# First stage of a decoder trunk: gate and up weights of units 0 and 1 loaded by halves of k, unit 1 computed from split weights, small tables issued later

## The chip, the cores and the metric

One core of one Trainium2 chip runs the whole program; nothing is shared with another core. The metric is the device time of one execution in microseconds, as the median of a few runs. TensorE (PE in the profile) multiplies, VectorE (DVE) and ScalarE (ACT) do the elementwise work, GpSimd (POOL) a little of it, and SyncE (SP) only issues transfers and waits.

## The reference

A trunk of two layers on 256 tokens of width 1024, in float32. Each layer is a sandwich: feed-forward, mixer, feed-forward, each followed by a layer norm of `alpha*x + sub`. The mixer of layer 0 pools over trailing windows, that of layer 1 is a sliding-window attention.

```python
def swiglu(x, w_gate, w_up, w_down):
    h = jax.nn.silu(x @ w_gate) * (x @ w_up)
    return h @ w_down
...
    for i in range(DEPTH):
        x = post_norm(x, 0.5 * swiglu(x, ffn_w_gate[i, 0], ffn_w_up[i, 0], ffn_w_down[i, 0]), ln_g[i, 0], ln_b[i, 0])
        ...
        x = post_norm(x, mix, ln_g[i, 1], ln_b[i, 1])
        x = post_norm(x, 0.5 * swiglu(x, ffn_w_gate[i, 1], ffn_w_up[i, 1], ffn_w_down[i, 1]), ln_g[i, 2], ln_b[i, 2])
```

Gate and up weights are 1024 x 2816, down weights 2816 x 1024. The change touches only the first of the four feed-forwards, and of it the start.

## The kernel before, in words

A feed-forward goes by 22 units of 128 hidden channels. For a unit, PE makes gate and up (hidden channels on the partitions, 256 tokens in the row, contraction over k = 8 blocks of 128 input channels); ACT applies silu, DVE multiplies; PE then adds the unit's share of the down product to four PSUM banks.

Nearly all products use split operands. A float32 matrix is cut into a high part (ACT copies it into the type `fp32r`, which PE takes in one pass) and a low part (DVE subtracts the high part from the original), and three products (high x high, high x low, low x high) stand for the full one. `g_split` makes the parts `g_hi` and `g_lo` of a gate/up unit in two halves (gate, then up), `d_split` those of a down unit. `three` (lines 1285 to 1287) is the plain form of the three products, used for the units in `DIRECT`; the others use the wider form of lines 1353 to 1356.

**The first stage** differs. The input x arrives, PE transposes its two blocks of 128 tokens (line 1392), and copies of the transposed x are made twice: raw float32 in `xf` (stored in `qT`), and split in `xT`. `RAW_UNITS = 2` units are computed from the raw float32 weights as they land in `raw_g`, with no split: gate of unit 0 for one token block at a time (`gate_up_raw`, line 1296, 128 columns each), then up of unit 0 and gate and up of unit 1 (`gate_up_first`, line 1305, 256 columns). A raw float32 product shows in the trace as two matmuls. Unit 2 is the first from split weights.

**Order of the work.** Every engine has a list written out by hand, and semaphores tie the lists together. SP issues, in this order: x of tokens 0 to 127, gate of unit 0 (all k, 128 columns, 512 KB), x of tokens 128 to 255, up of unit 0, gate of unit 1, up of unit 1, down of unit 0; then `load_gate_up(0, 1)`, which brings units 2 and 3 together ("the second pair" below; 1 MB of gate, 1 MB of up), and down of units 1 to 3; then units 4 and 5 (the third pair), whose place in `raw_g` is that of units 0 and 1, once `g_used` says that PE has read them. ACT's queue issues four small loads first: the identity matrix for the transposes, the positions (256 elements of 4 bytes), the sinks (128 rows of 64 bytes) and three masks (192 KB). The positions are first read by DVE in `rotary_tables`, after unit 2; sinks and masks in the attention of layer 1.

Of the kernel before, what the change touches and what calls it, by code (L numbers as in the profile page):

```python
# [21 lines left out]
P = 128  # L22
# [24 lines left out]
RAW_UNITS = 2  # L47
# [23 lines left out]
def trunk_kernel(nc, x, positions, ln_g, ln_b, w_gate, w_up, w_down, pool_w, pool_b, pool_scale,  # L71
# [8 lines left out]
    with ExitStack() as ctx:  # L80
# [62 lines left out]
        unit0_in = [sem("unit0_gate_in"), sem("unit0_up_in"), sem("unit0_down_in")]  # L143
# [147 lines left out]
        def _(sp):  # L291
# [7 lines left out]
            def load_gate_up(f, c, it=0):  # L299
# [3 lines left out]
                if f == 0 and c == 2:  # L303
                    sp.wait_ge(g_used, RAW_UNITS)
                elif f > 0 or c > 2:
                    sp.wait_ge(g_lo_done, 2 * (X0[f] + 2 * c - 2) + 8 * it)
# [20 lines left out]
            first = raw_g[:, 0, :, :].rearrange("p m (k f) -> p m k f", k=KT)  # L327
            for t in range(TT):
                sp.dma_start(xn[:, t, :], x[0, t * P:(t + 1) * P, :]).then_inc(x_in[t], 16)
                sp.dma_start(first[:, t, :, 0:P], (gate_v, up_v)[t][0, :, :, 0:P]).then_inc(unit0_in[t], 16)  # L330
            for m, w in enumerate((gate_v, up_v)):
                sp.dma_start(first[:, m, :, P:2 * P], w[0, :, :, P:2 * P]).then_inc(g_in[0], 16)
# [212 lines left out]
        def _(act):  # L545
            def g_split(f, u, it=0, halves=(0, 1)):

                X, G, src = split_unit(f, u)
                if halves[0] == 0:
                    act.wait_ge(g_in[(G // 2) % 2], 32 * (G // 4 + 1) + 32 * it)  # L550
# [3 lines left out]
                    elif f == 0:  # L554
                        after(act, g_used, 0 if u < 4 else G - 1 + 4 * it)
                    else:
                        after(act, g_used, G0[f] + ((-1, -2, 0, 2) if f == 2 else (-1, 0, 0, 2))[u] if u < 4 else G - 1 + 4 * it)
                for half in halves:
                    act.activation(g_half(g_hi, g_slot(f, u), half), src(G, half), ACT.Copy).then_inc(g_hi_done, 1)  # L559
# [9 lines left out]
            def silu_of(f, u, it=0):  # L569
# [3 lines left out]
                else:  # L573
                    act.wait_ge(gu_done, WIDE * f + u - RAW_UNITS + 1 + 4 * it)
# [13 lines left out]
            def unit(f, u, it=0):  # L588
# [14 lines left out]
                if f == 0 and u == 0:  # L603
                    g_split(0, RAW_UNITS)
# [47 lines left out]
            def enter(f):  # L652

                def between():
                    g_split(f, RAW_UNITS)
                    silu_tokens(f, 0)
# [3 lines left out]
            act.dma_start(cst[:, 0, :], masks[0]).then_inc(ident_in, 16)  # L660
            act.dma_start(pos_i[:, :], positions[0].rearrange("(t p) -> p t", p=P), allow_slow_non_contiguous=True).then_inc(small_in, 16)
            act.dma_start(sinkb[:, :], sinks[0:1, :].to_broadcast([P, NQ])).then_inc(small_in, 16)
            act.dma_start(cst[:, 1:4, :], masks[1:4].rearrange("m p q -> p m q")).then_inc(cst_in, 16)

            act.wait_ge(consts, 1)
            act.activation(sm[:, 0, 0, 0:1], mhalf[:, :], ACT.Silu)
            channel_major(0)
            for f in range(FFNS):
                if f == 0:
                    d_split(D0[0])  # L670
# [192 lines left out]
        def _(dve):  # L863
# [22 lines left out]
            def gate_up_sum(f, u, it=0):  # L886

                dve.wait_ge(low_done, WIDE * f + u - RAW_UNITS + 1 + 4 * it)
# [13 lines left out]
            def unit(f, u, it=0):  # L902
# [14 lines left out]
                if f == 0 and u == 0:  # L917
                    g_split(0, RAW_UNITS)
# [26 lines left out]
            def enter(f, last_low=None):  # L945
# [5 lines left out]
                g_split(f, RAW_UNITS)  # L951
# [104 lines left out]
            for f in range(FFNS):  # L1056
                if f == 0:
                    d_split(D0[0])
# [222 lines left out]
        def _(pe):  # L1281
# [7 lines left out]
            def gate_up_raw(t):  # L1289

                if t == 0:
                    pe.wait_ge(unit0_in[0], 16)
                for k in range(KT):
                    if k % 4 == 0:
                        pe.wait_ge((xf_lo_done, xf_up_done)[k // 4], t + 1)
                    pe.matmul(unit_bank(0, 0)[:, t * P:(t + 1) * P], raw_unit(0, 0)[:, k, :], xf[:, t, k, :], start=k == 0, stop=k == KT - 1)

            def gate_up_first(u, m):

                if u == 0:  # L1300
                    pe.wait_ge(unit0_in[m], 16)
                elif m == 0:
                    pe.wait_ge(g_in[0], 32)
                for k in range(KT):
                    last = pe.matmul(unit_bank(u, m)[:, 0:S], raw_unit(u, m)[:, k, :],  # L1305
                                     xf[:, :, k, :], start=k == 0, stop=k == KT - 1)
                if m == 1:
                    last.then_inc(g_used, 1)
# [31 lines left out]
            def gate_up(f, u, it=0, ms=(0, 1)):  # L1340

                X, slot = X0[f] + u, g_slot(f, u)
                pe.wait_ge(g_lo_done, 2 * X + 2 + 8 * it)
                pe.wait_ge(hf_done, UNITS * f + u - 1 + 4 * it)
# [144 lines left out]
```

## Time and profile before

| | us |
|---|---|
| three runs | 856.15, 4164.74, 856.45 |
| median | 856.45 |
| the profiled execution | 856.27 |
| its span, first to last instruction | 854.5 |
| PE busy | 840.5 (98% of the span) |
| DVE, ACT busy | 561.7, 420.1 |

One of the three runs stands alone at 4164.74 us; the median is not moved by it. The span is 1.8 us shorter than the time of the same execution. PE is busy in 98% of the span, and its share is lowest in the first of 40 slices (7 tenths), the stage that is changed. Matmul durations in a timeline include the pipeline, so the pace is read from the starts of consecutive matmuls.

### The profile page before, as it was taken

What the parts mean: (1) busy time and instruction counts of PE and PEld (TensorE: products, weight loads), DVE (VectorE), ACT (ScalarE), POOL (GpSimd) and SP (SyncE); (2) the same over time, 40 slices, a digit from 0 to 9 for tenths busy, and PEclk for the clock granted to TensorE, in tenths of its full rate; (3) what the DMA queues carried; (4) which work ended last, traced back from release to release, by engine and by line L of the source; (5) the groups of instructions that cost most, each with busy time, mean ns of one, the idle gap of its engine ahead of it and who ended that gap; (6) DMA issues with size and microseconds to landing.
All of it is one profiled execution on the core that took longest, in us unless ns stands there. A gap on an engine that the chain in (4) does not pass through costs nothing.

```text
span 854.5 us, 12150 instructions
## 1 busy us (share of the span) xinstructions
PE 840.5 (98%) x4484; PEld 712.2 (83%) x4484; DVE 561.7 (66%) x778; ACT 420.1 (49%) x653; POOL 45.3 (5%) x59
## 2 busy tenths in 40 slices
PE   7999999999999999999999999999999999999996
PEld 6888888888888888888888888888767888888885
DVE  2785655679846565668665655669899855656556
ACT  2554454552535454554454454553576544544541
POOL 0060000014000000002000000001001000000000
PEclk9999999999999999999999999999999999999999
DMA  9997555382855565456646555653445475465501
GB/s 276 349 333 244 175 196 175 121 295 72 272 190 193 192 201 195 152 179 238 220 148 219 173 196 178 215 198 123 148 154 189 161 237 184 162 217 175 196 0 50
DMA packets 116142, 162.17 MB, mean 190 GB/s; under 512 B 3936, under 2 KB 97632, under 8 KB 116112
## 3 DMA queue, kind: packets, MB, share of 16 engines
q1 hardware_dynamic: 112656, 152.06, 53.4%
q0 software_dynamic: 2496, 9.44, 3.2%
q8 instruction: 19, 0.31, 0.2%
q10 hardware_dynamic: 960, 0.27, 0.1%
q14 instruction: 11, 0.09, 0.0%
HBM read 160.70 MB, written 1.05 MB: 189 GB/s over the span
## 4 chain that ended last, share of the span: by engine, by line
PE 95%; DVE 3%; DMA 1%; ACT 1%; issue 1%; POOL 0%; DVEq 0%; SPq 0%; ACTq 0%
PE ps L1356 29%; PE ps L1354 17%; PE ps L1285 11%; PE ps L1286 11%; PE ps L1287 11%; PE ps L1353 4%; PE ps L1320 1%; PE ps L1323 1%; PE ps L1327 1%; PE ps L1305 1%; PE ps L1148 1%; PE ps L1151 1%; PE ps L1157 1%; PE ps L1392 1%; PE ps L1097 1%; DMA raw_g<-in_ffn_w_gate 1%
## 5 line engine op out<-in xcount | busy, mean ns | idle before, releaser
L1356 PE MATMUL ps<-xT,g_hi 128*128 128x512 f32 x1064 | 379.3, 396 | 0.0
L1354 PE MATMUL ps<-xT,g_lo 128*128 128x256 f32 x1216 | 314.1, 279 | 0.0
L1354 PEld LDWEIGHTS ps<-xT,g_lo 128*128 128x128 f32 x1216 | 229.2, 188 | 12.5
L880 DVE TENSOR_TENSOR g_lo<-raw_g,g_hi 128x1024 fp32r<-128x1024 f32 x179 | 220.5, 1235 | 23.1 <-ACT g_hi L559 23.1
L1356 PEld LDWEIGHTS ps<-xT,g_hi 128*128 128x128 f32 x1064 | 199.7, 188 | 41.2
L890 DVE TENSOR_TENSOR gu<-ps,gu 128x512 f32<-128x512 f32 x76 | 52.6, 692 | 221.9 <-ACT gu L582 221.9
L559 ACT ACTIVATE g_hi<-raw_g 128x1024 fp32r<-128x1024 f32 x184 | 192.0, 1050 | 4.5 <-DMA raw_g<-in_ffn_w_up 2.9
L582 ACT ACTIVATE gu<-ps 128x512 f32<-128x512 f32 x76 | 45.4, 597 | 273.6 <-PE ps L1356 273.6
L1285 PE MATMUL ps<-d_hi,hT_hi 128*128 128x512 f32 x352 | 137.9, 392 | 0.0
L1286 PE MATMUL ps<-d_lo,hT_hi 128*128 128x512 f32 x352 | 137.1, 389 | 0.0
L1287 PE MATMUL ps<-d_hi,hT_lo 128*128 128x512 f32 x352 | 137.0, 389 | 0.0
L884 DVE TENSOR_TENSOR d_lo<-raw_d,d_hi 128x1024 fp32r<-128x1024 f32 x96 | 117.2, 1224 | 5.0 <-ACT d_hi L567 4.9
L567 ACT ACTIVATE d_hi<-raw_d 128x1024 fp32r<-128x1024 f32 x96 | 99.9, 1047 | 3.7 <-DMA raw_d<-in_ffn_w_down 3.7
L1287 PEld LDWEIGHTS ps<-d_hi,hT_lo 128*128 128x128 f32 x352 | 66.1, 188 | 14.1
L1286 PEld LDWEIGHTS ps<-d_lo,hT_hi 128*128 128x128 f32 x352 | 66.1, 188 | 13.8
L1285 PEld LDWEIGHTS ps<-d_hi,hT_hi 128*128 128x128 f32 x352 | 66.1, 188 | 11.2 <-DVE hT_lo L900 0.8
L1353 PE MATMUL ps<-xT,g_hi 128*128 128x512 f32 x152 | 60.3, 396 | 0.0
L586 ACT ACTIVATE hT_hi<-hf_sink 128x256 fp32r<-128x256 f32 x82 | 34.3, 419 | 34.7 <-DVE hf_sink L895 34.3
L900 DVE TENSOR_TENSOR hT_lo<-hf_sink,hT_hi 128x256 fp32r<-128x256 f32 x82 | 34.4, 419 | 3.4 <-ACT hT_hi L586 3.4
L895 DVE TENSOR_TENSOR hf_sink<-gu 128x256 f32<-128x256 f32 x76 | 33.2, 437 | 1.0 <-ACT gu L576 1.0
L576 ACT ACTIVATE gu<-gu 128x256 f32<-128x256 f32 x76 | 30.9, 406 | 3.3 <-DVE gu L890 3.3
L394 POOL TENSOR_TENSOR g_lo<-raw_g,g_hi 128x1024 fp32r<-128x1024 f32 x5 | 12.0, 2394 | 367.1 <-ACT g_hi L559 342.6
(163 smaller groups left out, 680.4 us busy)
## 6 DMA issues: line engine op xcount, KB each, us to landing
raw_d<-in_ffn_w_down SPq DMA_DIRECT2D x87, 512.0 KB, 4.0
raw_g<-in_ffn_w_gate SPq DMA_DIRECT2D x43, 1024.0 KB, 5.6
raw_g<-in_ffn_w_up SPq DMA_DIRECT2D x43, 1024.0 KB, 8.0
raw_g<-in_attn_w_qkv SPq DMA_DIRECT2D x6, 1024.0 KB, 6.5
raw_d<-in_attn_w_o SPq DMA_DIRECT2D x8, 512.0 KB, 3.7
gb<-in_ln_g POOLq DMA_DIRECT2D x5, 512.0 KB, 3.8
gb<-in_ln_b POOLq DMA_DIRECT2D x4, 512.0 KB, 5.9
xn<-in_x SPq DMA_DIRECT2D x2, 512.0 KB, 5.8
```

Of the source, the lines that this page charges most:

```text
L559: act.activation(g_half(g_hi, g_slot(f, u), half), src(G, half), ACT.Copy).then_inc(g_hi_done, 1)
L567: act.activation(d_hi[:, E % D_SLOTS, :], raw_d[:, (E // 2) % 2, E % 2, :], ACT.Copy).then_inc(d_hi_done, 1)
L582: act.activation(gu[:, u % 2, :, :], both[:, :, S:2 * S], ACT.Copy).then_inc(low_done, 1)
L880: dve.tensor_tensor(g_half(g_lo, g_slot(f, u), half), src(G, half), g_half(g_hi, g_slot(f, u), half).bitcast(f32), ALU.subtract).then_inc( ...
L884: dve.tensor_tensor(d_lo[:, E % D_SLOTS, :], raw_d[:, (E // 2) % 2, E % 2, :], d_hi[:, E % D_SLOTS, :].bitcast(f32), ALU.subtract).then_in ...
L890: dve.tensor_tensor(gu[:, u % 2, :, :], both[:, :, 0:S], gu[:, u % 2, :, :], ALU.add).then_inc(gu_done, 1)
L1285: pe.matmul(out_, l_hi, r_hi, start=start, stop=False)
L1286: pe.matmul(out_, l_hi, r_lo, start=False, stop=False)
L1287: return pe.matmul(out_, l_lo, r_hi, start=False, stop=stop)
L1353: pe.matmul(bank, w_hi, xT[:, k, :, :], start=True, stop=False)
L1354: last = pe.matmul(bank[:, S:2 * S], w_lo, xT_hi[:, k, :], start=False, stop=False)
L1356: last = pe.matmul(bank, w_hi, xT[:, k, :, :], start=False, stop=k == KT - 1)
```

## The change

The first loads are cut in another way: gate of units 0 and 1 together (256 columns) for the lower four blocks of k, then for the upper four; then up of both in the same two halves. Each piece is 512 KB as before, but its rows are 1 KB instead of 512 B. Only unit 0 is now computed raw (`RAW_UNITS = 1`), its gate by halves of k: lower half for tokens 0 to 127, then (after the transposes of the second block) for tokens 128 to 255, then the upper half for all 256 tokens. Unit 1 is split by ACT and DVE and goes through `three`. The positions, sinks and masks are issued by ACT after its last copy of the transposed x, ahead of the split of unit 1. The third pair's load waits for the raw unit and for the low parts of unit 1.

```diff
-RAW_UNITS = 2
+RAW_UNITS = 1
+FIRST = 2
...
                 if f == 0 and c == 2:
                     sp.wait_ge(g_used, RAW_UNITS)
-                elif f > 0 or c > 2:
+                if f > 0 or c >= 2:
                     sp.wait_ge(g_lo_done, 2 * (X0[f] + 2 * c - 2) + 8 * it)
...
-            first = raw_g[:, 0, :, :].rearrange("p m (k f) -> p m k f", k=KT)
+            def load_first(m, half, s):
+
+                dst = raw_g[:, 0, m, :].rearrange("p (k f) -> p k f", k=KT)
+                ks = slice(4 * half, 4 * half + 4)
+                sp.dma_start(dst[:, ks, :], (gate_v, up_v)[m][0, :, ks, 0:2 * P]).then_inc(s, 16)
+
             for t in range(TT):
                 sp.dma_start(xn[:, t, :], x[0, t * P:(t + 1) * P, :]).then_inc(x_in[t], 16)
-                sp.dma_start(first[:, t, :, 0:P], (gate_v, up_v)[t][0, :, :, 0:P]).then_inc(unit0_in[t], 16)
-            for m, w in enumerate((gate_v, up_v)):
-                sp.dma_start(first[:, m, :, P:2 * P], w[0, :, :, P:2 * P]).then_inc(g_in[0], 16)
+                load_first(0, t, unit0_in[t])
+            for half in range(2):
+                load_first(1, half, g_in[0])
...
                 if halves[0] == 0:
-                    act.wait_ge(g_in[(G // 2) % 2], 32 * (G // 4 + 1) + 32 * it)
+                    if f == 0 and u == 1:
+                        act.wait_ge(unit0_in[0], 16)
+                        act.wait_ge(unit0_in[1], 16)
+                    else:
+                        act.wait_ge(g_in[(G // 2) % 2], 32 * (G // 4 + 1) + 32 * it)
...
                 for half in halves:
+                    if f == 0 and u == 1 and half == 1:
+                        act.wait_ge(g_in[0], 32)
                     act.activation(g_half(g_hi, g_slot(f, u), half), src(G, half), ACT.Copy).then_inc(g_hi_done, 1)
...
             act.dma_start(cst[:, 0, :], masks[0]).then_inc(ident_in, 16)
+            act.wait_ge(consts, 1)
+            act.activation(sm[:, 0, 0, 0:1], mhalf[:, :], ACT.Silu)
+            channel_major(0)
             act.dma_start(pos_i[:, :], positions[0].rearrange("(t p) -> p t", p=P), allow_slow_non_contiguous=True).then_inc(small_in, 16)
             act.dma_start(sinkb[:, :], sinks[0:1, :].to_broadcast([P, NQ])).then_inc(small_in, 16)
             act.dma_start(cst[:, 1:4, :], masks[1:4].rearrange("m p q -> p m q")).then_inc(cst_in, 16)
-
-            act.wait_ge(consts, 1)
-            act.activation(sm[:, 0, 0, 0:1], mhalf[:, :], ACT.Silu)
-            channel_major(0)
             for f in range(FFNS):
                 if f == 0:
+                    g_split(0, 1)
                     d_split(D0[0])
...
-            def gate_up_raw(t):
-
-                if t == 0:
-                    pe.wait_ge(unit0_in[0], 16)
+            def raw_gate(half, ts):
+
+                pe.wait_ge(unit0_in[half], 16)
+                for t in ts:
+                    pe.wait_ge((xf_lo_done, xf_up_done)[half], t + 1)
+                tok = slice(ts[0] * P, (ts[-1] + 1) * P)
+                for k in range(4 * half, 4 * half + 4):
+                    pe.matmul(unit_bank(0, 0)[:, tok], raw_unit(0, 0)[:, k, :], xf[:, ts[0]:ts[-1] + 1, k, :], start=k == 0 and ts[0] == 0, stop=k == KT - 1)
+
+            def raw_up():
+
+                pe.wait_ge(g_in[0], 32)
                 for k in range(KT):
...
-                pe.wait_ge(g_lo_done, 2 * X + 2 + 8 * it)
-                pe.wait_ge(hf_done, UNITS * f + u - 1 + 4 * it)
+                if (f, u) != (0, 1):
+                    pe.wait_ge(g_lo_done, 2 * X + 2 + 8 * it)
+                    pe.wait_ge(hf_done, UNITS * f + u - 1 + 4 * it)
                 for m in ms:
+                    if (f, u) == (0, 1):
+                        pe.wait_ge(g_lo_done, m + 1)
...
                 if f == 0:
-                    gate_up_raw(0)
+                    raw_gate(0, (0,))
                     transposes(e, 1)
-                    gate_up_raw(1)
-                    gate_up_first(0, 1)
-                    gate_up_first(1, 0)
-                    gate_up_first(1, 1)
+                    raw_gate(0, (1,))
+                    raw_gate(1, (0, 1))
+                    raw_up()
+                    pe.wait_ge(x_lo_done, 4)
+                    gate_up(0, 1)
                     ffn_down(0, 0)
                     gate_up(0, 2)
```

The remaining edits give counts of semaphores their new base. DVE makes the low parts of unit 1 right after the low parts of x.

TensorE's list at its start, before (a row stands for one or more products, `x7` for seven, the semaphores that it waits for in brackets):

```order
L1296 MATMUL ps<-qT,raw_g 128x128 [waits xf_lo_done,unit0_gate_in]
L1296 MATMUL ps<-qT,raw_g 128x128 x3
L1296 MATMUL ps<-qT,raw_g 128x128 [waits xf_up_done]
L1296 MATMUL ps<-qT,raw_g 128x128 x3
L1392 MATMUL ps<-cst,xn 128x128 [waits x_in1]
...
L1296 MATMUL ps<-qT,raw_g 128x128 [waits xf_lo_done]
...
L1305 MATMUL ps<-qT,raw_g 128x256 [waits unit0_up_in]
L1305 MATMUL ps<-qT,raw_g 128x256 x7
L1305 MATMUL ps<-qT,raw_g 128x256 [waits g_in0]
L1305 MATMUL ps<-qT,raw_g 128x256 x15
```

and the same place in the changed kernel:

```order
L1309 MATMUL ps<-qT,raw_g 128x128 [waits xf_lo_done,gate_low_k_in]
L1309 MATMUL ps<-qT,raw_g 128x128 x3
L1403 MATMUL ps<-cst,xn 128x128 [waits x_in1]
...
L1309 MATMUL ps<-qT,raw_g 128x128 [waits xf_lo_done,gate_low_k_in]
L1309 MATMUL ps<-qT,raw_g 128x128 x3
L1309 MATMUL ps<-qT,raw_g 128x256 [waits xf_up_done,gate_high_k_in]
L1309 MATMUL ps<-qT,raw_g 128x256 x3
L1315 MATMUL ps<-qT,raw_g 128x256 [waits g_in0]
L1315 MATMUL ps<-qT,raw_g 128x256 x7
L1298 MATMUL ps<-xT,g_hi 128x256 [waits g_lo_done,x_lo_done]
L1299 MATMUL ps<-xT,g_hi 128x256
L1300 MATMUL ps<-xT,g_lo 128x256
```

Between the two groups of transposes stand four raw products instead of eight; the 16 raw products of unit 1 have become 48 split ones (16 times the last three rows). Up of unit 0 now waits for `g_in0`, that is for both halves of up.

ScalarE's list before, from its second row:

```order
L661 DMA pos_i<-in_positions 128x2x1
L662 DMA sinkb<-in_attn_sinks 128x16
L663 DMA cst<-in_masks 128x3x128
L666 ACT_TABLE_LOAD
L666 ACTIVATE sm<-mhalf 128x1 [waits consts]
...
L647 ACTIVATE xT<-ps 128x4x128 [waits tr_done]
L567 ACTIVATE d_hi<-raw_d 128x1024 [waits unit0_down_in]
```

and in the changed kernel, from the end of the copies of x:

```order
L659 ACTIVATE xT<-ps 128x4x128 [waits tr_done]
L676 DMA pos_i<-in_positions 128x2x1
L677 DMA sinkb<-in_attn_sinks 128x16
L678 DMA cst<-in_masks 128x3x128
L571 ACTIVATE g_hi<-raw_g 128x1024 [waits gate_high_k_in,gate_low_k_in]
L571 ACTIVATE g_hi<-raw_g 128x1024 [waits g_in0]
L579 ACTIVATE d_hi<-raw_d 128x1024 [waits unit0_down_in]
```

Three DMA issues and two copies stand between the last copy of x and the split of down unit 0.

## Rows read from the trace of the kernel before

**Rows 1.** Page, part 4: share of the span of each engine in the chain.

```profile
PE 95%; DVE 3%; DMA 1%; ACT 1%; issue 1%; POOL 0%; DVEq 0%; SPq 0%; ACTq 0%
```

**Rows 2.** Windows view, PE alone: stretch, length, busy (count), clock, DMA share, GB/s.

```profile
14.70:180.00 165.30, 165.30 (x871) 1.00 0.69 233
```

**Rows 3.** Timeline of PE: start, us, engine, line, operation, count, idle before.

```profile
4.72 1.97 PE L1392 MATMUL ps<-cst,xn 128*128 128x128 f32 x8 [4.72 <-DMA cst<-in_masks]
7.43 3.78 PE L1296 MATMUL ps<-qT,raw_g 128*128 128x128 f32 x16 [0.74 <-DMA raw_g<-in_ffn_w_gate]
11.01 1.63 PE L1392 MATMUL ps<-cst,xn 128*128 128x128 f32 x8
12.85 2.05 PE L1296 MATMUL ps<-qT,raw_g 128*128 128x128 f32 x16 [0.21 <-DVE qT L1053]
14.74 10.53 PE L1305 MATMUL ps<-qT,raw_g 128*128 128x256 f32 x48
...
24.91 0.58 PE L1285 MATMUL ps<-d_hi,hT_hi 128*128 128x512 f32 x1
...
27.83 0.39 PE L1353 MATMUL ps<-xT,g_hi 128*128 128x512 f32 x1
```

**Rows 4.** Groups by line in 9:10, 11.2:13, 14:15 us: busy us, mean ns, idle.

```profile
L1296 PE MATMUL ps<-qT,raw_g 128*128 128x128 f32 x7 | 1.7, 421 | 0.0
...
L1392 PE MATMUL ps<-cst,xn 128*128 128x128 f32 x8 | 1.6, 375 | 0.0
...
L1296 PE MATMUL ps<-qT,raw_g 128*128 128x128 f32 x9 | 1.2, 275 | 0.0
```

**Rows 5.** Timeline of PE in the last unit: first and last of 49 rows.

```profile
182.39 0.28 PE L1285 MATMUL ps<-xT,g_hi 128*128 128x256 f32 x1
...
188.14 0.40 PE L1285 MATMUL ps<-d_hi,hT_hi 128*128 128x512 f32 x1
```

**Rows 6.** DMA issues at 1.66, 4.66 and 13.37 us: KB each, us to landing.

```profile
xn<-in_x SPq DMA_DIRECT2D x1, 512.0 KB, 7.8
...
raw_g<-in_ffn_w_up SPq DMA_DIRECT2D x1, 512.0 KB, 12.0
...
raw_g<-in_ffn_w_up SPq DMA_DIRECT2D x1, 1024.0 KB, 10.6
```

**Rows 7.** Timeline of SP: start and length of each DMA issue.

```profile
1.66 0.57 SPq L329 DMA_DIRECT2D xn<-in_x  x1
...
4.66 5.89 SPq L332 DMA_DIRECT2D raw_g<-in_ffn_w_up  x1
...
13.37 1.43 SPq L309 DMA_DIRECT2D raw_g<-in_ffn_w_up  x1
```

**Rows 8.** Windows view, all engines; last columns PE clock, DMA share, GB/s.

```profile
5.00:8.50 3.50, 2.76 (x13) 2.36 (x13) 0.69 (x1) 1.57 (x3) 0.00 (x0) 1.00 0.62 191
8.50:11.00 2.50, 2.50 (x13) 2.50 (x13) 0.00 (x0) 0.00 (x0) 0.00 (x0) 1.00 1.06 314
11.00:14.00 3.00, 2.79 (x19) 2.55 (x19) 1.90 (x4) 1.33 (x3) 0.00 (x0) 1.00 1.20 290
16.00:21.00 5.00, 5.00 (x25) 4.38 (x24) 1.56 (x2) 1.68 (x3) 0.00 (x0) 1.00 1.10 351
```

**Rows 9.** DMA view of 5:8.5 us: packets by size.

```profile
DMA packets 735, 0.67 MB, mean 191 GB/s; under 512 B 288, under 2 KB 614, under 8 KB 735
```

**Rows 10.** Timeline of ACT: two of four issues, two pieces of work.

```profile
1.18 0.46 ACTq L661 DMA_DIRECT2D pos_i<-in_positions  x1
...
2.32 0.46 ACTq L663 DMA_DIRECT2D cst<-in_masks  x1
...
13.17 1.08 ACT L647 ACTIVATE xT<-ps 128x512 fp32r<-128x512 f32 x2
...
23.96 2.01 ACT L559 ACTIVATE g_hi<-raw_g 128x1024 fp32r<-128x1024 f32 x2 [2.90 <-DMA raw_g<-in_ffn_w_up]
```

**Rows 11.** Timeline of DVE: the low halves of unit 2.

```profile
25.05 2.36 DVE L880 TENSOR_TENSOR g_lo<-raw_g,g_hi 128x1024 fp32r<-128x1024 f32 x2 [3.53 <-ACT g_hi L559]
```

## What I expected

> **What bounds the kernel now.** I read the chain of waits first: PE is 95% of it [rows 1]. PE is also busy without a gap from 14.70 to 180.00 us [rows 2]. So the change is worth what it moves the point at which PE enters this unbroken stretch, and nothing of what ACT, DVE or the queues save by themselves; with most of the rest of the span on PE too, I carry the whole shift to the end. I take as that point the start of the split products of unit 2, at 27.83 us, the first thing that both kernels do alike.
>
> The timeline of PE gives the way there [rows 3]. It waits until 4.72 us for the identity matrix, transposes the first token block, waits 0.74 us for gate of unit 0, does 16 raw matmuls of 128 columns, the second transposes, 16 more, 48 raw matmuls of 256 columns, and at 24.91 the first down product. Two paces lie in it. From 9 to 10 us a raw matmul of 128 columns takes 421 ns, from 14 to 15 us 275 [rows 4]; by starts, the first block's 16 run from 7.43 to 11.21 at 0.236 us each, the second's from 12.85 to 14.74 at 0.118 [rows 3]. That is a factor of two, TensorE at 1.2 and then at 2.4 GHz, although the clock column says 1.00 in every one of these windows [rows 8]. The mean of 375 ns over the second transposes [rows 4] puts the rise about two thirds through them, at about 12.2 us. PE had then been at work since 7.43 us, for 4.8 us.
>
> Then the transfers. The DMA engines moved only 191 GB/s from 5 to 8.5 us, with a busy share of 0.62, then 314, then 290 with 512-byte rows at a share of 1.20, and 351 from 16 to 21 us with 1 KB rows [rows 8]. In the slow stretch 288 of the 735 packets are under 512 B [rows 9]: these are the positions (4 bytes each) and the sinks (64). Landings are start plus time [rows 6, 7]: x of the second block 1.66 + 7.8 = 9.5 us, the last of the four gate/up pieces of units 0 and 1 at 4.66 + 12.0 = 16.7, the second pair's up at 13.37 + 10.6 = 24.0. ACT waited for this last one 2.90 us [rows 10], and DVE finished unit 2's low parts at 25.05 + 2.36 = 27.4 us [rows 11], 0.4 us before PE wanted them. So transfers are nearly as tight there as PE.
>
> **The change part by part, PE first.**
> 1. Eight raw matmuls leave the place ahead of the second transposes: 8 x 0.236 = 1.9 us, so those could start at 9.3 instead of 11.2. Their x landed at 9.5 before. If it still does, the raw products of the second block start at 9.5 + (12.85 - 11.21) = 11.1; if the stall in the transfers goes, the 0.74 us of idle goes too and they start at 10.5. I take 10.8; before it was 12.85.
> 2. From there, lower gate of the second block: 8 matmuls, slow until 12.2, then fast, to about 12.5. Upper gate, 8 matmuls of 256 columns at (24.91 - 14.74)/48 = 0.212 us [rows 3]: 1.7, to 14.2. Up of unit 0: 16 x 0.212 = 3.4, to 17.6.
> 3. Unit 1 from split weights: 48 matmuls. The last unit has the same 48, and its starts go from 182.39 to 188.14 [rows 5], 5.75 us, against 32 x 0.212 = 6.8 raw. To 23.3.
> 4. Down of unit 0, 2.9 as before (24.91 to 27.83), to 26.3. PE alone gains 27.8 - 26.3 = 1.5 us (1.4 to 1.8 by the start in 1).
>
> The waits that are new. Gate of unit 1 needs both of its parts at 17.6, up at 20.5. ACT ends its copies of x 1.4 us after the second block's raw start (13.17 + 1.08 against 12.85 [rows 10, 3]), so at 12.2; the three issues that now stand there take 2.32 + 0.46 - 1.18 = 1.6 us [rows 10]; two copies of 1.0 us and DVE's 1.2 us behind each give 16.1 for gate and 17.3 for up: covered by 1.5 and by 3 us. Queued behind them, the split of down unit 0 moves to about 18.5 and that unit's silu and product to 20; down starts at 23.3, covered. The positions are read only after unit 2; issued near 12.2 us they have until DVE is past 27.4, and if they came later than that DVE would stall there.
>
> Up of unit 0 now waits for both halves of up, the fourth gate/up piece in order. It landed at 16.7 us; I need it at 14.2. Off that come the 197 KB of masks at 314 GB/s, 0.6 us; the stall from 5 to 8.5 us, in which 0.67 MB passed where 314 GB/s would have brought 1.10, 1.4 us; and the longer rows. For these 2.10 MB I take 302 GB/s (the mean of 314 and 290) against 351: 6.9 - 6.0 = 0.9 us. Together 13.8 us, in time by 0.4. Bounds: the masks alone, 16.0, and all three, 13.8.
>
> The rule against the last term is in the Trainium skill, "DMA: Bandwidth & Descriptors", section Specifications: transfers reach line rate from 512 B up. By it both row sizes run alike, the 0.9 us would be zero and the landing 14.7. The trace disagrees so far, 290 against 351 GB/s.
>
> **Then the second pair.** The small tables still go ahead of it, only later, so its landing gains neither the masks nor the stall: 0.9 us for the rows (bounds 0 and 0.9 + 1.4), low parts of unit 2 at 27.4 - 0.9 = 26.5. This is later than PE's 26.3, so it sets the end of the sum: unit 2 starts at 26.5, **1.3 us earlier**. The third pair's load, which waited for PE to read unit 1 (to 24.9), can be asked for once unit 1's low parts are there, near 17.3. It stands behind the second pair and down 1 to 3 in the same queue and so takes nothing from them. Against the profiled execution: 856.27 - 1.3 = 855.0. The median of the runs is 0.2 above that execution, so I say **855.2 us**. This case's own range is 854.4 to 855.8. A measurement of this kernel can tell about 2% from no change, 17 us; nothing here is near that.
>
> **The rivals.**
> - *The clock rises later.* There are now more breaks early on: fewer products before the transposes, a wait for x of the second block, then the copy. Before, the rise came 4.8 us after the last idle of any length. If PE's unbroken work now begins at 10.8, the same 4.8 us put it at 15.6: 3.4 us at half pace, 1.7 us lost, unit 2 at 28.0, 0.2 later than before: 856.7. If it comes at 17.6, 1 us more is lost: 857.5. From a rise at about 15.2 on, the kernel is slower than before. For it: the first stretch (transposes, 0.74 us of idle, raw work) did not bring the rise by 8.8 us. Against: the idle pieces are short, and the work on both sides of them may do. 30%. The Trainium skill, "TensorE: Matmul & The Clock Gate", Part 1, has slow as the default state and sustained activity as what ends it, which is this rival's mechanism.
> - *The loads don't get faster.* The stall from 5 to 8.5 us could come from the start of the transfers itself and not from the small packets, or the longer rows bring nothing. Then up lands between 14.7 and 16.0 and PE waits up to 1.8 us for it, and unit 2's parts stay near 27.4. Gain 0 to 0.6: 855.8 to 856.5. 20%.
> - *The loads get faster than I allow.* The small tables pass beside full queues of 1 KB and 4 KB rows without a stall; the second pair lands 2.3 us earlier and PE's own 1.8 us is the gain: 854.6. With the second block's x early too, transposes and all, 2.3 us: 854.1. 10%.
> - The forecast keeps 40%.
>
> **The numbers.** 854.0 to 857.3 takes in all four but the far end of the late clock. Faster by over 2%: 1%; within 2%: 98%; slower by over 2%: 1%, for a wait that I have not seen.
>
> **What would show it.** In the changed kernel's timeline the second transposes start before 10 us; the 256-column raw matmuls of upper gate start near 12.5 with 0.21 us between starts (0.43 would be the late clock); up of unit 0 starts at 14.2 with no DMA wait before it; the 48 split matmuls go at 0.12 us; ACT waits for the second pair and unit 2's products start at 26.5. Between 5 and 8.5 us the transfers should run at over 300 GB/s. It would be wrong if a wait for `g_lo` shows ahead of unit 1, if PE waits for up, or if the gain is there at unit 2 and gone at 180 us.

## The result, and the profile after

The changed kernel takes 853.52 us (median of 8 runs, 853.04 to 854.59), the kernel before 856.33 (8 runs, of which the one at 4164.74 us does not move the median). The ratio is 0.9969, 95% interval 0.9959 to 0.9979: 2.8 us faster, more than twice the 1.3 us in the sum, and 0.5 us below the low end of the range. It is faster beyond its interval, though far from 2%.

The profiled execution took 854.33 us with a span of 852.5, one of the slower of the eight; against the profiled one of before it gains 1.94 us.

The timeline of PE (start, us, engine, line, operation, count, idle before) answers to [rows 3]:

```profile
4.52 1.97 PE L1403 MATMUL ps<-cst,xn 128*128 128x128 f32 x8 [4.52 <-DMA cst<-in_masks]
6.51 2.04 PE L1309 MATMUL ps<-qT,raw_g 128*128 128x128 f32 x8
8.35 1.42 PE L1403 MATMUL ps<-cst,xn 128*128 128x128 f32 x8
10.20 2.86 PE L1309 MATMUL ps<-qT,raw_g 128*128 128x128 f32 x16 [0.44 <-DVE qT L1065]
12.90 3.62 PE L1315 MATMUL ps<-qT,raw_g 128*128 128x256 f32 x16
16.16 0.47 PE L1298 MATMUL ps<-xT,g_hi 128*128 128x256 f32 x1
...
22.11 0.40 PE L1298 MATMUL ps<-d_hi,hT_hi 128*128 128x512 f32 x1
...
25.69 0.50 PE L1364 MATMUL ps<-xT,g_hi 128*128 128x512 f32 x1 [0.68 <-DVE g_lo L892]
```

The idle of 0.74 us for gate is gone. The second transposes start at 8.35 us instead of 11.01, the second block's raw work at 10.20 instead of 12.85, and all 16 matmuls there (8 of 128 and 8 of 256 columns; the row names only the first form) are over by 12.90: 2.7 us, where 8 x 0.118 + 8 x 0.212 = 2.6 us is the fast pace. So TensorE was at 2.4 GHz by 10.2 us, at least 2 us sooner than before. Down 0 starts at 22.11 instead of 24.91, 2.8 us earlier. Unit 2 starts at 25.69 instead of 27.83, 2.1 us earlier, behind a wait of 0.68 us that is new, for DVE's low parts of unit 2.

The reason is in the timelines of ACT and DVE; the first row of each shows the new work, the last answers to [rows 10, 11]:

```profile
10.10 0.39 ACTq L676 DMA_DIRECT2D pos_i<-in_positions  x1
...
22.18 2.01 ACT L571 ACTIVATE g_hi<-raw_g 128x1024 fp32r<-128x1024 f32 x2 [4.34 <-DMA raw_g<-in_ffn_w_up]
```

```profile
12.69 2.36 DVE L892 TENSOR_TENSOR g_lo<-raw_g,g_hi 128x1024 fp32r<-128x1024 f32 x2 [0.24 <-ACT g_hi L571]
...
23.27 2.36 DVE L892 TENSOR_TENSOR g_lo<-raw_g,g_hi 128x1024 fp32r<-128x1024 f32 x2 [4.97 <-ACT g_hi L571]
```

ACT waits 4.34 us for the second pair, which lands at 22.2 us instead of 24.0, and DVE ends unit 2's low parts at 25.63. The transfers, windows view for PE (stretch, length, PE busy, clock, DMA share, GB/s), to be held against [rows 8]:

```profile
5.00:8.50 3.50, 3.48 (x16) 1.00 1.01 360
8.50:11.00 2.50, 2.06 (x16) 1.00 1.12 369
11.00:14.00 3.00, 3.00 (x17) 1.00 1.05 367
14.00:17.00 3.00, 3.00 (x18) 1.00 0.89 241
```

From 5 to 14 us the rate is 360 to 369 GB/s instead of 191, 314 and 290. The stall turns up again, smaller, from 14 to 17 us at 241: the small loads were issued from 10.10 us on. The landings, with issue at 1.18, 1.66 and 5.89 us: gate's first piece 5.9, second block's x 8.2 (before 9.5), second pair's up 22.2:

```profile
raw_g<-in_ffn_w_gate SPq DMA_DIRECT2D x1, 512.0 KB, 4.7
...
xn<-in_x SPq DMA_DIRECT2D x1, 512.0 KB, 6.5
...
raw_g<-in_ffn_w_up SPq DMA_DIRECT2D x1, 1024.0 KB, 16.3
```

### The profile page after: what moved, and what is told of

It reads as the page before. It is cut to its first block, busy times and chain, and to the rows that moved or that the text cites. A ratio compares the mean times of both kernels' runs of the same rounds, so it can differ in the third digit from the quotient of the medians.

```text
span 852.5 us, 12176 instructions
## 1 busy us (share of the span) xinstructions
PE 838.6 (98%) x4492; PEld 710.6 (83%) x4492; DVE 562.7 (66%) x780; ACT 422.6 (50%) x655; POOL 45.4 (5%) x59
## 4 chain that ended last, share of the span: by engine, by line
PE 93%; DVE 3%; DMA 2%; ACT 1%; issue 1%; SPq 1%; POOL 0%; DVEq 0%; ACTq 0%
PE ps L1367 29%; PE ps L1365 17%; PE ps L1298 11%; PE ps L1299 11%; PE ps L1300 11%; PE ps L1364 4%; DMA raw_g<-in_ffn_w_up 2%; PE ps L1328 1%; PE ps L1331 1%; PE ps L1335 1%; PE ps L1161 1%; PE ps L1164 1%; PE ps L1170 1%; PE ps L1110 1%; PE ps L1403 1%; PE ps L1123 1%
## 5 line engine op out<-in xcount | busy, mean ns | idle before, releaser
L892 DVE TENSOR_TENSOR g_lo<-raw_g,g_hi 128x1024 fp32r<-128x1024 f32 x181 | 221.4, 1227 | 24.8 <-ACT g_hi L571 24.8
L1367 PEld LDWEIGHTS ps<-xT,g_hi 128*128 128x128 f32 x1064 | 199.7, 188 | 41.2
L571 ACT ACTIVATE g_hi<-raw_g 128x1024 fp32r<-128x1024 f32 x186 | 194.4, 1052 | 6.2 <-DMA raw_g<-in_ffn_w_up 4.3
L1298 PEld LDWEIGHTS ps<-d_hi,hT_hi 128*128 128x128 f32 x352 | 66.1, 188 | 11.2 <-DVE hT_lo L912 0.8
L1364 PEld LDWEIGHTS ps<-xT,g_hi 128*128 128x128 f32 x152 | 28.5, 188 | 3.9 <-DVE g_lo L892 1.1
```

The costliest lines, as they stand in the source:

```text
L892: dve.tensor_tensor(g_half(g_lo, g_slot(f, u), half), src(G, half), g_half(g_hi, g_slot(f, u), half).bitcast(f32), ALU.subtract).then_inc( ...
L1298: pe.matmul(out_, l_hi, r_hi, start=start, stop=False)
L1364: pe.matmul(bank, w_hi, xT[:, k, :, :], start=True, stop=False)
L1367: last = pe.matmul(bank, w_hi, xT[:, k, :, :], start=False, stop=k == KT - 1)
```

## The experiments

Two theories on what the sum missed. **Transfers:** the small loads ahead of the weights and the 512-byte rows cost more than I allowed. **Clock:** TensorE's rise from 1.2 to 2.4 GHz comes sooner since PE no longer idles. The rival to both is that the gain is the 16 raw products taken from PE. The table holds for each kernel the median, the ratio to the runs of before on the same chip (95% interval), and, from its profile, the start of down 0 and of unit 2 on PE, the landing of the second pair (where ACT begins to split it) and the time of that one execution.

| kernel | median us | ratio | down 0 | unit 2 | pair | profiled us |
|---|---|---|---|---|---|---|
| before | 856.33 | 1 | 24.91 | 27.83 | 23.96 | 856.27 |
| changed | 853.52 | 0.9969 (0.9959 to 0.9979) | 22.11 | 25.69 | 22.18 | 854.33 |
| changed, again | 853.35 | 0.9966 (0.9954 to 0.9978) | 21.98 | 24.73 | 20.99 | 853.24 |
| tables_only | 855.21 | 0.9986 (0.9977 to 0.9995) | 23.93 | 26.88 | 22.01 | 855.47 |
| tables_first | 855.41 | 0.9991 (0.9982 to 1.0) | 24.12 | 26.87 | 22.09 | 855.45 |
| tables_last | 853.41 | 0.9969 (0.9957 to 0.9981) | 22.42 | 25.17 | 19.75 | 853.75 |
| short_rows | 855.26 | 0.9988 (0.9979 to 0.9997) | 23.92 | 27.78 | 24.27 | 856.54 |
| unit1_raw | 854.71 | 0.9980 (0.9971 to 0.9989) | 22.84 | 25.77 | 20.41 | 854.35 |
| warm | 853.49 | 0.9967 (0.9955 to 0.9979) | 21.86 | 24.94 | 21.44 | 853.56 |
| warm_last | 852.96 | 0.9962 (0.9949 to 0.9976) | 21.91 | 24.65 | 19.75 | 853.03 |
| positions_first | 854.39 | 0.9980 (0.9970 to 0.9990) | 23.16 | 25.91 | 21.11 | 854.29 |
| rest_first | 855.59 | 0.9990 (0.9981 to 1.0) | 24.47 | 27.22 | 22.18 | 855.56 |
| gate_whole | 853.61 | 0.9972 (0.9961 to 0.9984) | 22.46 | 25.20 | 21.00 | 853.59 |
| idle_first | 855.06 | 0.9987 (0.9978 to 0.9996) | 24.20 | 26.94 | 20.74 | 855.57 |

Profiled time less unit 2's start is 828.3 to 828.8 us in all fourteen rows. So in every one of these executions whatever moved that start moved the end by as much, to 0.4 us, and the rows ahead of it tell what moved it. The starts and the landing are those of one execution, though, and two profiles of the changed kernel differ by 0.96 us at unit 2. What a kernel is worth is therefore read from the medians, and why from the profiles.

**tables_only**, the kernel before with the small loads later:

```diff
-            act.dma_start(pos_i[:, :], ...)
-            act.dma_start(sinkb[:, :], ...)
-            act.dma_start(cst[:, 1:4, :], ...)
             act.wait_ge(consts, 1)
             act.activation(sm[:, 0, 0, 0:1], mhalf[:, :], ACT.Silu)
             channel_major(0)
+            act.dma_start(pos_i[:, :], ...)
+            act.dma_start(sinkb[:, :], ...)
+            act.dma_start(cst[:, 1:4, :], ...)
```

> The kernel before with one edit: positions, sinks and masks are issued by ACT after its copies of x. Theory (the small packets stall the first loads): 5 to 8.5 us runs above 300 GB/s instead of 191, x of the second block lands near 8.2 us instead of 9.5, the second transposes still wait for 16 raw products of the first block and the second block's raw work starts near 12 us, unit 2 starts 0.5 to 1.0 us earlier, time 855.3 to 855.8. Rival (the stall belongs to the start of the transfers): 5 to 8.5 us stays near 191 GB/s, time within 0.3 us of before.

Unit 2 starts 0.95 us earlier and the median says 855.21, 0.9 under the runs of before on the same chip (856.10) and 0.1 under the theory's range. Windows, then the timeline of PE:

```profile
5.00:8.50 3.50, 3.48 (x17) 1.00 1.10 332
8.50:11.00 2.50, 2.50 (x14) 1.00 1.20 291
...
14.00:17.00 3.00, 3.00 (x16) 1.00 1.15 331
```

```profile
6.61 3.75 PE L1295 MATMUL ps<-qT,raw_g 128*128 128x128 f32 x16
10.15 1.36 PE L1391 MATMUL ps<-cst,xn 128*128 128x128 f32 x8
11.86 2.05 PE L1295 MATMUL ps<-qT,raw_g 128*128 128x128 f32 x16 [0.34 <-DVE qT L1052]
...
26.88 0.39 PE L1352 MATMUL ps<-xT,g_hi 128*128 128x512 f32 x1
```

The first stretch runs at 332 GB/s with gate and up still in 512-byte rows, so the stall was the small loads' doing and not that of a start of transfers. Only 291 follow, against 369 in the changed kernel: that part I put down to the rows. The second pair lands at 22.01, 1.95 us sooner, although all three small loads still go ahead of it; issued from 11.85 us on, they leave the rate at 331 from 14 to 17 us, when 351 packets of ACT's queue pass. In this kernel they cost a fraction of what they did at the start; in the changed one, issued at 10.10 us, they cost more (241). My sum had said that the pair gains nothing from this edit.

**tables_first**, the changed kernel with the three issues back ahead of ACT's table load.

> The changed kernel with the three small loads back at their old place, ahead of the table load of ACT. Theory: the 191 GB/s stretch is back, x of the second block lands at 9.5 us, the last piece of up near 15.5 us instead of 11.1, so PE waits for up about 1 us; unit 2 starts near 27 us, time 854.8 to 855.8, 1.3 to 2.3 us over the changed kernel. Rival (the clock's earlier rise or the split unit is the gain): time within 0.5 us of the changed kernel's 853.5.

```profile
5.00:8.50 3.50, 2.60 (x12) 1.00 0.71 210
8.50:11.00 2.50, 2.50 (x13) 1.00 1.06 354
11.00:14.00 3.00, 2.98 (x18) 1.00 1.10 361
```

```profile
PE ps L1309 <- DMA raw_g<-in_ffn_w_gate: 0.9, 1, 0.9
PE ps L1315 <- DMA raw_g<-in_ffn_w_up: 0.6, 1, 0.6
```

```profile
9.33 1.97 PE L1403 MATMUL ps<-cst,xn 128*128 128x128 f32 x8
```

The rate is 210 GB/s from 5 to 8.5 us, PE waits 0.9 us for gate (views of PE's waits give us in total, times, longest) and 0.6 for up, the second transposes run at the slow pace throughout, and the time is up by 1.9 to 2.1 us (855.41 against 853.52 and 853.35). So the early place of the tables costs 1.9 us here, idle and late clock taken together, and 0.9 us in the kernel before (tables_only). This kernel and the one before have the same small loads at the same place, and their first pieces have the same sizes in the same order; in the transfers they differ by the rows and by what is in the pieces: 210 against 191, 354 against 314, 361 against 290 [rows 8], and the second pair lands at 22.09 us, 1.87 sooner.

**tables_last**, the small loads issued by ACT after unit 0, when the second pair has landed (`small_tables` holds the three issues):

```diff
                 for u in range(2 if f > 0 else 0, 4):
                     unit(f, u)
+                    if f == 0 and u == 0:
+                        small_tables()
```

> The changed kernel with the three small loads issued after unit 0's split of the next down weights, when the second pair has landed. Theory: no stall from 14 to 17 us, the second pair lands near 21.2 us instead of 22.2, unit 2's low parts are there before PE is done with down 0 (24.8 us), PE's 0.7 us wait is gone; time 0.5 to 1.0 us under the changed kernel, 852.5 to 853.0. Rival (the second pair is late for another reason, such as sheer bytes): landing and time as in the changed kernel, 853.5.

```profile
14.00:17.00 3.00, 3.00 (x17) 1.00 1.10 349
```

```profile
19.75 2.01 ACT L571 ACTIVATE g_hi<-raw_g 128x1024 fp32r<-128x1024 f32 x2 [1.59 <-DMA raw_g<-in_ffn_w_up]
```

```profile
8.42 1.92 PE L1407 MATMUL ps<-cst,xn 128*128 128x128 f32 x8
10.35 3.03 PE L1313 MATMUL ps<-qT,raw_g 128*128 128x128 f32 x16
```

The stall from 14 to 17 us is gone (349 GB/s against 241), the pair lands at 19.75 us, sooner than expected, and PE waits for nothing at unit 2. But the median, 853.41, does not move, against the 852.5 to 853.0 that I expected. In this profile the second transposes took 1.92 us, so the clock rose later than in the changed kernel's, and PE's own path ended at 25.17. With the pair out of the way PE decides, and PE scatters with the clock. That this holds for the unprofiled executions too is not shown. The changed kernel a second time is the mirror of this.

**again**, the changed kernel unaltered.

> The changed kernel once more, as a second profile of the same program. If the clock's rise is tied to what PE does, it comes at 9.1 us again and unit 2 starts near 25.7 us; if its moment is chance, it comes at another time by up to some us, and the time moves only where PE and not the second pair's landing decides: 853.0 to 854.6.

```profile
8.50 1.14 PE L1403 MATMUL ps<-cst,xn 128*128 128x128 f32 x8
10.08 2.86 PE L1309 MATMUL ps<-qT,raw_g 128*128 128x128 f32 x16 [0.44 <-DVE qT L1065]
...
24.73 0.39 PE L1364 MATMUL ps<-xT,g_hi 128*128 128x512 f32 x1
```

```profile
20.99 2.01 ACT L571 ACTIVATE g_hi<-raw_g 128x1024 fp32r<-128x1024 f32 x2 [3.27 <-DMA raw_g<-in_ffn_w_up]
```

The second transposes take 1.14 us, the pair lands at 20.99, and unit 2 starts at 24.73 with no wait. The clock had risen by about 8.5 us here and in the first profile only within the transposes, so its moment is not fixed by PE's list alone. The landing of the pair differs by 1.2 us between two profiles of one program, and the 0.68 us that PE waited for it make most of the 0.8 us by which the first profiled execution, 854.33, lies over the median. Two more kernels have the same list of transfers up to the second pair, unit1_raw and warm: over these four profiles the rate from 14 to 17 us was 241, 251, 311 and 296 GB/s and the pair landed at 22.18, 20.99, 20.41 and 21.44. Here unit 2 starts 3.1 us ahead of before.

**short_rows**, the changed kernel with each 512 KB piece cut in two by columns:

```diff
-                sp.dma_start(dst[:, ks, :], (gate_v, up_v)[m][0, :, ks, 0:2 * P]).then_inc(s, 16)
+                for c in range(2):
+                    sp.dma_start(dst[:, ks, c * P:(c + 1) * P], ...).then_inc(s if c == 0 else cols_in[2 if m else half], 16)
```

> The changed kernel with each 512 KB piece of the first gate and up cut into two loads of 128 columns (rows of 512 B), all waits for both. Theory (rows of 512 B pass slower): 290 to 314 GB/s instead of 350 to 380 from 7 to 11 us, last piece of up 1 us later, second pair 0.9 us later, unit 2 starts 0.7 to 1 us later, time 854.2 to 854.7. Rival (from 512 B up the row size does not matter): landings and time as in the changed kernel.

```profile
5.00:8.50 3.50, 1.83 (x9) 1.00 0.96 287
8.50:11.00 2.50, 2.50 (x13) 1.00 1.03 290
```

```profile
PE ps L1315 <- DMA raw_g<-in_ffn_w_gate: 1.7, 1, 1.7
PE ps L1371 <- DVE g_lo L897: 1.0, 1, 1.0
```

287 and 290 GB/s, the pair at 24.3 us, unit 2 at 27.78: two to three times the expected loss in the trace, 1.7 to 1.9 us in the medians, and the runs scatter over 2.9 us. Part of it may be the doubled number of loads (eight instead of four), since PE waited 1.7 us for the first gate and [rows 3] show 0.74 with rows of the same size. The cleaner pair for the rows is the kernel before and tables_first; this one confirms only the direction.

**unit1_raw**, PE computes unit 1 by raw products as before, loads and order otherwise as changed (the third pair waits for `g_used` 2).

> The changed kernel with PE computing unit 1 by raw products again (32 of 256 columns instead of 48 split ones; ACT and DVE still make the parts, the third pair waits for PE). PE's path is 6.8 instead of 5.8 us, 1.0 us longer. If PE alone set unit 2's start the time would rise by 1.0 to 854.5; since the second pair sets it with 0.7 us to spare, I expect unit 2 to start 0.2 to 0.4 us later and 853.7 to 854.0.

```profile
12.67 10.52 PE L1315 MATMUL ps<-qT,raw_g 128*128 128x256 f32 x48
...
22.84 0.58 PE L1298 MATMUL ps<-d_hi,hT_hi 128*128 128x512 f32 x1
```

The 48 raw matmuls take 22.84 - 12.67 = 10.2 us, where the changed kernel needs 22.11 - 12.90 = 9.2 for 16 raw and 48 split ones: 1.0 us more, and down 0 takes 0.2 more. The median rises by 1.2 to 1.4 us and not by the 0.2 to 0.4 that I gave it: the pair landed at 20.41, so PE alone set unit 2's start. The split unit is worth 1.1 us on PE's path and 1.2 to 1.4 in the medians, and it is not the whole gain.

**warm**, six raw products of a constant tile on PE before the identity matrix arrives.

```diff
+            gp.memset(aux[:, 0:P], 1.0).then_inc(warm_in, 1)
...
+            pe.wait_ge(warm_in, 1)
+            for i in range(6):
+                pe.matmul(unit_bank(1, 1)[:, 0:P], aux[:, 0:P], aux[:, 0:P], start=True, stop=True)
             pe.wait_ge(ident_in, 16)
```

> The changed kernel with six products of a constant tile (written by POOL) on PE ahead of the first transposes, into a bank that unit 1 writes anew. If the clock rises earlier for it (by 4.5 to 8 us), the first raw products and the second transposes run at twice the pace and the second block's raw work starts when its x and copies are there, 1 to 1.5 us earlier; but unit 2 waits for the second pair, so the time falls by 0 to 0.3 us, and PE's wait for the low parts of unit 2 grows to about 2 us.

```profile
0.99 2.93 PE L1412 MATMUL ps<-aux 128*128 128x128 f32 x12 [0.99 <-POOL aux L382]
...
8.41 1.11 PE L1405 MATMUL ps<-cst,xn 128*128 128x128 f32 x8
```

Twelve slow matmuls end at 3.92 us, PE idles 0.66 us, and the second transposes take 1.11 us, hardly less than the 1.14 of the kernel again. The products bought nothing ahead of 8.4 us: the expected rise by 4.5 to 8 us did not come, and the time, 853.49, is the changed kernel's. It would fit an idle that puts the rise off, since one of 0.66 us stands behind them; I did not test that one by itself.

**warm_last**, this together with tables_last.

> Both: six products ahead of the transposes and the small loads issued after the second pair. Theory: PE's path and the second pair are both earlier, unit 2 starts at 24.2 to 24.7 us, time 852.0 to 852.7, the lowest of all. Rival (second pair bound by bytes): 853.3 as with the products alone.

Unit 2 at 24.65 us, and 852.96: the lowest of all, in the five runs 852.83 to 853.24. Its interval (0.9949 to 0.9976) overlaps that of the changed kernel, so the 0.4 to 0.6 us under it are not shown. The expected 24.2 to 24.7 rested on an earlier rise that did not happen; the pair, at 19.75, is out of the way as in tables_last.

**positions_first** and **rest_first**, the changed kernel with only the positions, or only sinks and masks, back at the old place.

> The changed kernel with the positions (256 elements of 4 bytes) alone back ahead of ACT's table load; sinks and masks stay later. Theory (the 4-byte elements make the stall): about 1 us of low rate between 4.5 and 7 us, gate's first piece lands near 7.0 us instead of 5.9 and PE waits for it 0.4 to 0.9 us, the clock rises after 11 us, unit 2 starts 1 to 1.5 us later, 854.3 to 855.2. Rival (sinks and masks make it): rate above 330 GB/s from 5 to 8.5 us and time as in the changed kernel.

```profile
5.00:8.50 3.50, 2.65 (x13) 1.00 0.85 274
```

```profile
PE ps L1309 <- DMA raw_g<-in_ffn_w_gate: 0.9, 1, 0.9
```

> The changed kernel with sinks (128 rows of 64 bytes) and masks (384 rows of 512 bytes) back at the old place and the positions later. Theory: a smaller stall than with the positions, 270 to 320 GB/s from 5 to 8.5 us, no wait of PE for gate, up's last piece at 12 us and not waited for; 853.4 to 854.3. Rival (these make the stall): 210 GB/s from 5 to 8.5 us and 855.4.

```profile
5.00:8.50 3.50, 1.66 (x8) 1.00 0.71 232
```

```profile
PE ps L1309 <- DMA raw_g<-in_ffn_w_gate: 1.8, 1, 1.8
```

274 and 232 GB/s from 5 to 8.5 us, waits for gate of 0.9 and 1.8 us, 854.39 and 855.59. Both groups stall the first loads, and I had the order wrong: sinks and masks, 512 rows of 64 and 512 bytes against 256 elements of 4, are the worse and cost as much as all three (855.41). Which of the two it is, and why, is not settled.

**gate_whole**, both pieces of gate loaded ahead of the second block's x, and each block's raw products done together.

```diff
                 sp.dma_start(xn[:, t, :], x[0, t * P:(t + 1) * P, :]).then_inc(x_in[t], 16)
-                load_first(0, t, unit0_in[t])
+                if t == 0:
+                    load_first(0, 0, unit0_in[0])
+                    load_first(0, 1, unit0_in[1])
...
                     raw_gate(0, (0,))
+                    raw_gate(1, (0,))
                     transposes(e, 1)
                     raw_gate(0, (1,))
-                    raw_gate(1, (0, 1))
+                    raw_gate(1, (1,))
```

> The changed kernel without the halves of k on PE: both pieces of gate are loaded ahead of the second block's x, and each block's 16 raw products are done together (128 columns each). Theory (the order by halves saves 1.9 us ahead of the second transposes): second block's x lands at 9.5 us instead of 8.2, second transposes start near 10.2 instead of 8.4, second block's raw work near 11.8 instead of 10.2, unit 2 at 26.0 to 26.5, 854.5 to 855.0. Rival (second pair decides and PE's order is covered): within 0.4 us of the changed kernel.

```profile
6.60 3.18 PE L1311 MATMUL ps<-qT,raw_g 128*128 128x128 f32 x16
9.85 1.10 PE L1405 MATMUL ps<-cst,xn 128*128 128x128 f32 x8
11.39 2.02 PE L1311 MATMUL ps<-qT,raw_g 128*128 128x128 f32 x16 [0.44 <-DVE qT L1067]
```

The second transposes start 1.5 us later than in the changed kernel (9.85 against 8.35), but they are fast (1.10 us), and so is the end of the first block's raw work (the start of the transposes at 9.85 is 3.25 us behind the first raw matmul at 6.60; in the kernel before these 16 took 11.01 - 7.43 = 3.58); unit 2 comes at 25.20, 0.5 us after the second profile of the changed kernel, and the medians differ by 0.1 to 0.3, not by the 1.0 to 1.5 of the theory. The order by halves of k, the headline of the change, is its smallest part: within the scatter.

**idle_first**, one more wait on PE, with the transfers left alone:

```diff
                 if f == 0:
+                    pe.wait_ge(x_hi_done, 1)
                     raw_gate(0, (0,))
                     transposes(e, 1)
```

> The changed kernel with one wait more on PE: the first raw products wait for ACT's first high part of x, near 7.6 us, so that PE idles about 1.1 us there as it did for gate in the kernel before; transfers as in the changed kernel. Theory (an idle stretch between transposes and raw work puts off the clock's rise): second transposes start near 9.5 us and take 1.8 us or more, the second block's 16 raw matmuls start near 11.7 and part of them is slow, unit 2 at 26.2 to 26.8, 854.7 to 855.2. Rival (the rise's moment is not tied to the idle): second transposes fast (1.1 us), second block at 11.0, unit 2 at 25.5 or at the second pair if that is later, 853.9 to 854.2.

```profile
7.62 2.07 PE L1309 MATMUL ps<-qT,raw_g 128*128 128x128 f32 x8 [1.18 <-ACT xT L659]
9.49 1.91 PE L1403 MATMUL ps<-cst,xn 128*128 128x128 f32 x8
11.43 3.74 PE L1309 MATMUL ps<-qT,raw_g 128*128 128x128 f32 x16
15.00 3.62 PE L1315 MATMUL ps<-qT,raw_g 128*128 128x256 f32 x16
...
24.20 0.40 PE L1298 MATMUL ps<-d_hi,hT_hi 128*128 128x512 f32 x1
```

This is an idle by itself. PE idles 1.18 us, the second transposes take 1.91 us instead of 1.42 or 1.14, and the 16 raw matmuls from 11.43 last to 15.00, 3.6 us instead of 2.7, so that much of them ran slow. Down 0 starts at 24.20, 2.1 us after the 22.11 of the changed kernel: 1.1 of it is the idle passed on, the other 1.0 the pace. The transfers were as fast as ever and the pair lay ready at 20.74. The median rises by 1.5 to 1.7 us to 855.06, and the profiled execution, 855.57, is 0.5 slower than that; so over the runs the pace is worth 0.4 to 0.6 us, and 1.0 in the one that was profiled. All eleven runs lie above the rival's 853.9 to 854.2.

Does the idle fix the moment of the rise? Eight transposes take 1.97 us at the slow pace and 1.08 to 1.14 at the fast one, so the moment can be estimated from what the second ones and the raw work around them took. In the eight profiles with no idle between the first transposes and the raw work the rise comes at about 8.5 us (the changed kernel again, unit1_raw, warm, warm_last), 9 to 9.5 (changed, gate_whole) and 10.7 (tables_only, tables_last). In the six with one it comes at about 10.8 (positions_first), 11.3 (tables_first), 11.6 (short_rows), 12.2 (before), 13.0 (rest_first) and 13.3 (idle_first). These moments are estimates, and five of the six kernels with an idle differ in their transfers too; idle_first alone has nothing but the idle. So the idle puts the rise off, by some 2.8 us on the mean, and with or without it the moment scatters by over 2 us.

## Why the prediction was wrong

Two terms of the sum had the wrong size: the pace on PE's path, and the landing of the second pair. Both had to be wrong for the result to come out, as unit 2 waits for the later of the two: with PE at 26.3 or the pair's low parts at 26.5, either alone would have held it there.

*Step 1, the start of the second block's raw work.* 10.8 us expected (10.5 to 11.1), 10.20 measured, below the early end. The stall went, x landed at 8.2 and PE's 0.74 us of idle went with it. The early bound was itself too late: eight raw matmuls less and no idle give 12.85 - 1.9 - 0.74 = 10.2. (By starts a slow raw matmul is (11.01 - 7.43)/16 = 0.224 us; the 0.236 came from the end of the last one, 11.21. That changes 1.9 to 1.8.)

*Step 2, the pace: this failed.* I kept the rise of the clock at 12.2 us and let it come at 15.6 in a rival. I had read that it came 4.8 us after PE's last idle, and had in step 1 just removed that idle. Put together, the two give 4.5 + 4.8 = 9.3 us, and the second block's work ran fast from 10.2. That the first profile comes so near to 9.3 is luck in part, as the moment scatters from 8.5 to 10.7. The two gate parts took 2.7 us, not 3.4, and the transposes ahead of them were shorter too. The rival had taken the small pause for the second copy (0.44 us, up to 10.20) as the last idle; by then the clock was up. The Trainium skill, "TensorE: Matmul & The Clock Gate", Part 1, has it that activity releases the throttle; the trace agrees, with the fast pace reached by 10.2 us, and idle_first shows the reverse side.

*Steps 3 and 4.* Up of unit 0 did not wait. The split unit took 22.11 - 16.16 = 5.95 us, not 5.75, down 0 2.75 (24.73 - 21.98, where nothing waited) and not 2.9. PE's own path thus ended near 24.8 and not 26.3: a gain of 3.0 us instead of 1.5. Of the difference, 0.6 us are step 1 and 0.7 the pace in step 2.

*The new waits.* The split of unit 1 was covered, as said: DVE ended it at 15.05, and PE wanted it at 16.16. In front of it ACT's issues did not take the 1.6 us: they ran beside its copies of x, the first at 10.10 in the midst of them.

*The second pair: this failed as well.* The sum had 0.9 us, from the rows alone, with the claim that the small loads, moved but still ahead of it, cost it as much as ever. tables_only shows 1.95 us from moving them, and tables_first 1.87 from the rows (290 to 314 GB/s against 354 to 361). Both together gave 1.8 us in one profile of the changed kernel and 3.0 in the other; what is lost between is the stall that returns from 14 to 17 us, 241 GB/s, and that tables_last removes (4.2 us). The rate of 302 GB/s for the old rows was read fairly; the new rows in that place ran at 354 to 369 and not at the 351 of a later stretch. With the small loads out of the way at first in both, rows of 512 B moved 332 and 291 GB/s (tables_only) and rows of 1 KB 360 and 369. The Trainium skill, "DMA: Bandwidth & Descriptors", section Specifications, has line rate from 512 B on; this case's rates differ from that.

*The rivals.* The one with faster loads is what happened, at 10%, and the gain in its 854.1 was too small since it was laid over a PE path of 1.8 us. That the loads don't get faster is refuted by tables_only: the stall left with the small loads. The late clock did not occur in either profile of the changed kernel. idle_first, with the rise near 13.3 us, is the nearest to it that was made, and even it stays below the kernel before. (By its own terms a rise at 17.6 us gives 857.7, not 857.5.) The range ended at 854.0 because all four cases shared the rise at 12.2 us or later; none had it earlier. None of the three signs of being wrong showed either, since none of them looked at the moment of the rise or at a gain larger than forecast.

What is open: why the second pair's landing scatters by 1.2 us between runs of one program, why the clock's rise scatters by over 2 us, why the small loads cost the queues more at the start than later, and which of sinks and masks does the harm. The shares (tables 1.9 us, split unit 1.2 to 1.4, pace 0.4 to 1.0) overlap and do not add up to the 2.8.

## What to carry to other kernels

When an edit removes an idle stretch, ask what was counted from it: here TensorE's clock rose at least 2 us sooner, worth 0.4 to 1.0 us. Put small loads behind the big ones that an engine waits for first: taking the three tables back to the front cost 1.9 us of the 2.8. Moving them behind the second pair as well brought nothing more in the median. And read the point at which the engine that bounds the kernel enters its unbroken stretch: it accounts for the time of that execution to 0.4 us and shows which wait set it. It is one execution, though; two of the same program differed by 1.0 us there.

## What the hardware showed that I had not expected

Three small loads of some 200 KB on ACT's queue cut the rate of all transfers together from 360 to 210 GB/s for 3.5 us (tables_first), a loss of 0.5 MB. The Trainium skill, "DMA: Bandwidth & Descriptors", section Issuing engines are not separate DMA queues, says that loads of several engines interleave on the same 16 DMA engines; the trace agrees, in that SP's loads slow down while those of ACT's queue pass, and the size of the loss is this kernel's. Products on PE from 0.99 to 3.92 us, with an idle of 0.66 us behind them, did not bring the clock's rise ahead of 8.4 us (warm). And the clock column shows 1.00 even where the matmuls run at half pace, so at the start of a program only the starts of consecutive matmuls tell.
